# Software-pipelining the adaLN front and the windowed attention of a two-layer encoder trunk on eight cores

### What is the reference?

```python
def rmsnorm(t, w):
    tf = t.astype(jnp.float32)
    tf = tf * lax.rsqrt(jnp.mean(tf * tf, axis=-1, keepdims=True) + EPS)
    return (tf * w.astype(jnp.float32)).astype(t.dtype)

def sliding_window_attention(h, positions, w_in, w_out, sinks):   # 16 q heads, 2 kv heads of 64
    ...
    q = apply_partial_rope(q, cos, sin)
    k = apply_partial_rope(k, cos, sin)
    ...
    scores = jnp.einsum("bnqkgd,bnskd->bnkgqs", q, kb,
                        preferred_element_type=jnp.float32) * (ATTN_HEAD_DIM ** -0.5)
    scores = jnp.where(valid[None, :, None, None, None, :], scores, -jnp.inf)
    sink = sinks.astype(jnp.float32).reshape(1, 1, ATTN_KV_HEADS, ATTN_GROUP, 1, 1)
    m = jnp.maximum(jnp.max(scores, axis=-1, keepdims=True), sink)
    p = jnp.exp(scores - m)
    probs = p / (jnp.sum(p, axis=-1, keepdims=True) + jnp.exp(sink - m))
    o = jnp.einsum("bnkgqs,bnskd->bnqkgd", probs.astype(vb.dtype), vb)
    return o.reshape(B, S, ATTN_Q_DIM) @ w_out

def reference(...):
    c_act = jax.nn.silu(c)
    for i in range(DEPTH):
        mod = c_act @ ada_w[i] + ada_b[i]
        sh1, sc1, g1, sh2, sc2, g2 = [m[:, None, :] for m in jnp.split(mod, 6, axis=-1)]
        h = rmsnorm(x, norm1_w[i]) * (1.0 + sc1) + sh1
        y = attention (layer 0) or the gated recurrence (layer 1)
        x = x + g1 * y
        h = rmsnorm(x, norm2_w[i]) * (1.0 + sc2) + sh2
        x = x + g2 * conv_ffn(h, ffn_w_in[i], ffn_conv_w[i], ffn_conv_b[i], ffn_w_out[i])
    return rmsnorm(x, final_norm_w)
```

### What does the change do?

All of it lies in the program's first part. The second half of x is loaded from SyncE's queue and the first from ScalarE's. Fourteen matmuls on ones run before the broadcast of positions. The matmuls of modulation jobs 1 to 3 stand before the pieces that need only earlier input tiles; job 4 moves from after the output of unit 1 to before the scores of unit 1, job 5 to before the scores of unit 3. ScalarE copies only v out of PSUM; k and q are rotated by VectorE straight from PSUM (`rotate_from`), and a semaphore tells when a bank has been read. Projection tiles 6 and 7 of q both stand before the scores of unit 2, which stand before the turning of unit 0, so that scores are issued two units ahead.

```diff
             q0_unit = CHUNK
-            s_rows_f, s_bcast, s_bcast_used = (sem(f"unit_{n}") for n in (
-                "rows_cast", "rows_broadcast", "broadcast_read"))
-            s_xscaled, s_x_rest = sem("unit_x_scaled"), sem("x_rest_landed")
+            s_rows_f, s_bcast, s_xscaled = (sem(f"unit_{n}") for n in ("rows_cast", "rows_broadcast", "x_scaled"))
+            s_bcast_used, s_x_rest = s_bias_ready, s_valid
             ROWS_PS, COLS_PS = bank(6), bank(7)
-            COLS_LATE = bank(2)
+            s_qread = sem("unit_q_read")
+            WARM = 14
...
                 sp.dma_start(rows_i, rows_in).then_inc(s_pos, 16)
+                load_x(sp, 1, s_x_rest)
+                setup.sync_ident(sp)
+
+            def load_x(eng, i, landed):
                 half = KT * FIRST_WIN // 2
                 xf = x[:].rearrange("p k n -> p (k n)")
-                for i in range(2):
-                    sp.dma_start(xf[:, i * half:(i + 1) * half], x_first[:, i * half:(i + 1) * half])\
-                        .then_inc((s_x, s_x_rest)[i], 16)
-                setup.sync_ident(sp)
+                eng.dma_start(xf[:, i * half:(i + 1) * half], x_first[:, i * half:(i + 1) * half]).then_inc(landed, 16)
...
 
+            def unit_q_ps(tp):
+                ps = pair[2 if tp == 1 else 1][:].rearrange("p (t n) -> p t n", t=2)[:, :, 0:FIRST_Q]
+                return ps.rearrange("p t (c n) -> p c t n", n=CHUNK)
+
             def unit_scores(tp):
...
 
-                            pe.wait_ge(s_kq, T_Q + 1 + (n - T_Q - 4) + (n >= T_Q + 6) * 2)
+                            pe.wait_ge(s_qread, 1 if n < T_Q + 6 else 3)
                     while fresh[0] <= ks[-1]:
...
                     if tp == 0:
-                        pe.wait_ge(s_kq, T_V + 1)
+                        pe.wait_ge(s_kq, 1)
                     else:
...
                     if tp == 0:
-                        pe.wait_ge(s_kq, T_Q + 4)
+                        pe.wait_ge(s_qread, 2)
                     else:
...
                 setup.tensor(pe)
+                for _ in range(WARM):
+                    pe.matmul(bank(2)[:, 0:P], ones[:], ones[:], start=True, stop=True)
                 pe.wait_ge(s_rows_f, 1)
...
                 pe.wait_ge(s_cond, 1)
-                for b in range(KT // 2):
-                    ada.rows(pe, b, ROWS_PS)
-                    if b == 0:
-                        pe.wait_ge(n_attn.log_ready, 1)
-                    ada.row_columns(pe, b, COLS_PS)
-                    new = range(2 * b, 2 * b + 2)
-                    for n in range(T_K, T_Q + 2 * b if b < 3 else T_Q + 2):
-                        piece(n, new if n < T_Q + 2 * (b - 1) or b == 0 or b == 3 else range(0, 2 * b + 2))
+                ada.rows(pe, 0, ROWS_PS)
+                pe.wait_ge(n_attn.log_ready, 1)
+                ada.row_columns(pe, 0, COLS_PS)
+                for n in (T_K, T_V):
+                    piece(n, range(0, 2))
+                ada.rows(pe, 1, ROWS_PS)
+                ada.row_columns(pe, 1, COLS_PS)
+                for n in (T_Q, T_Q + 1):
+                    piece(n, range(0, 2))
+                for n in range(T_K, T_Q + 2):
+                    piece(n, range(2, 4))
+                ada.rows(pe, 2, ROWS_PS)
+                ada.row_columns(pe, 2, COLS_PS)
+                for n in (T_Q + 2, T_Q + 3):
+                    piece(n, range(0, 4))
+                for n in range(T_K, T_Q + 2):
+                    piece(n, range(4, 6))
+                ada.rows(pe, 3, ROWS_PS)
+                piece(T_Q + 2, range(4, 6))
+                ada.row_columns(pe, 3, COLS_PS)
+                piece(T_Q + 3, range(4, 6))
+                for n in range(T_K, T_Q + 4):
+                    piece(n, range(6, 8))
                 pe.wait_ge(s_ident, 16)
                 pe.wait_ge(ada.mod_ready, ada.made_by_job(3))
-                pe.wait_ge(s_kq, T_V + 1)
+                pe.wait_ge(s_kq, 1)
                 for c in range(FIRST_CHUNKS):
...
                 ins.then_inc(s_vT, 1)
-                piece(T_Q + 2, new)
-                piece(T_Q + 3, new)
                 piece(T_Q + 4, range(KT))
...
                 piece(T_Q + 5, range(KT))
+                ada.rows(pe, 4, ROWS_PS)
                 scores(1)
                 piece(T_Q + 6, range(KT))
-                turn(0)
-                output(0)
                 piece(T_Q + 7, range(KT))
+                ada.row_columns(pe, 4, ROWS_PS)
                 scores(2)
+                turn(0)
+                output(0)
+                pe.wait_ge(ada.mod_ready, ada.made_by_job(4))
+                ada.rows(pe, 5, ROWS_PS)
+                scores(3)
                 turn(1)
                 output(1)
-                ada.rows(pe, 4, ROWS_PS)
-                scores(3)
+                ada.row_columns(pe, 5, ROWS_PS)
                 turn(2)
                 output(2)
-                pe.wait_ge(s_kq, T_Q + 7)
-                ada.row_columns(pe, 4, COLS_LATE)
-                ada.rows(pe, 5, ROWS_PS)
                 turn(3)
                 output(3)
-                ada.row_columns(pe, 5, COLS_LATE)
...
 
-                def copy_tile(n):
-                    ws.wait_done(act, n)
-                    src = unit_tile_bank(n)
-                    if n < T_Q:
-                        act.activation((k1_raw, vT1)[n][:], src[:, 0:win], ACT.Copy).then_inc(s_kq, 1)
-                    else:
-                        act.activation(q1[:, :, n - T_Q], by_chunk(src[:, 0:FIRST_Q]), ACT.Copy).then_inc(s_kq, 1)
-
                 def copy_turned(tp):
...
 
+                load_x(act, 0, s_x)
                 setup.scalar(act)
...
                         act.activation(cos1[:], cos1[:], ACT.Sin, bias=half_pi[:, 0:1], scale=-1.0).then_inc(s_rope, 1)
-                for n in (T_K, T_V, T_Q, T_Q + 1):
-                    copy_tile(n)
+                ws.wait_done(act, T_V)
+                act.activation(vT1[:], unit_tile_bank(T_V)[:, 0:win], ACT.Copy).then_inc(s_kq, 1)
+                ws.hi_to(act, T_Q + 5)
                 act.wait_ge(s_vT, 1)
...
                     .then_inc(s_vwin, 1)
-                ws.hi_to(act, T_Q + 4)
-                copy_tile(T_Q + 2)
-                copy_tile(T_Q + 3)
-                ws.hi_to(act, T_Q + 6)
-                copy_tile(T_Q + 4)
-                exponents(0)
                 ws.hi_to(act, T_Q + 7)
-                copy_tile(T_Q + 5)
+                exponents(0)
+                ada.copy_row(act, 4, ROWS_PS)
                 exponents(1)
-                copy_tile(T_Q + 6)
                 copy_turned(0)
-                output_hi(0)
-                copy_tile(T_Q + 7)
                 exponents(2)
+                output_hi(0)
                 copy_turned(1)
-                output_hi(1)
-                ada.copy_row(act, 4, ROWS_PS)
+                ws.hi_to(act, T_AO)
+                ada.copy_row(act, 5, ROWS_PS)
                 exponents(3)
+                output_hi(1)
                 copy_turned(2)
+                ws.hi_to(act, T_AO + 1)
                 output_hi(2)
-                ws.hi_to(act, T_AO)
-                ada.copy_row(act, 5, ROWS_PS)
                 copy_turned(3)
-                ws.hi_to(act, T_AO + 1)
+                ws.hi_to(act, T_AO + 2)
                 output_hi(3)
...
 
+                def rotate_from(ps, raw, swapped, flat, c, s, read):
+
+                    st.add(dve.tensor_tensor(swapped, ps, s, ALU.mult))
+                    st.add(dve.tensor_tensor(raw, ps, c, ALU.mult))
+                    st.wait()
+                    if read is not None:
+                        dve.sem_inc(read, 1)
+                    st.link(dve.stream_shuffle(flat, flat, swap))
+                    dve.tensor_tensor(raw, raw, swapped, ALU.add).then_inc(s_rot, 1)
+
                 def reduce_angle(dst, src, unit):
...
                 def rotate_q(tp):
-                    dve.wait_ge(s_kq, T_Q + 2 * tp + 2)
+                    ws.wait_done(dve, T_Q + 2 * tp + 1)
                     if tp >= 2:
...
                     c, s = (by_chunk(t[:, q0_unit:]).unsqueeze(2).to_broadcast(shape) for t in (cos1, sin1))
-                    rotate(dve, st, q1[:, :, 2 * tp:2 * tp + 2],
-                           flat.rearrange("p (c t n) -> p c t n", c=FIRST_CHUNKS, t=2), flat, c, s)
+                    rotate_from(unit_q_ps(tp), q1[:, :, 2 * tp:2 * tp + 2],
+                                flat.rearrange("p (c t n) -> p c t n", c=FIRST_CHUNKS, t=2), flat, c, s, s_qread)
...
                         st.link(dve.tensor_scalar(sin1[:], sin1[:], vec[:, C_SIGN:C_SIGN + 1], None, ALU.mult))
-                dve.wait_ge(s_kq, 1)
-                rotate(dve, st, k1_raw[:], k1_swap[:], k1_swap[:], cos1[:], sin1[:])
-                ws.lo_to(dve, T_Q + 4)
+                ws.wait_done(dve, T_K)
+                rotate_from(unit_tile_bank(T_K)[:, 0:win], k1_raw[:], k1_swap[:], k1_swap[:], cos1[:], sin1[:], None)
                 rotate_q(0)
```

(96 more changed lines are left out.)

### Where does the old version spend its time?

One profiled execution on the slowest core, in us unless ns is written; L12 is line 12 of the kernel. 1 busy time (PEld: TensorE's weight loads), 2 busy tenths in 40 slices (PEclk: granted clock), 3 DMA queues, 4 the chain that ended last, 5 costly groups with the idle time before them and its releaser, 6 DMA issues.

```text
span 670.7 us, 11563 instructions; the slowest of 8 cores (654.7 to 670.7 us)
## 1 busy us (share of the span) xinstructions
PE 580.9 (87%) x4688; PEld 546.5 (81%) x4688; DVE 419.2 (63%) x762; ACT 292.9 (44%) x563; POOL 11.5 (2%) x14
## 2 busy tenths in 40 slices
PE   6568765678879999999999889879997899999992
PEld 3357763466769999999999879879997799999992
DVE  4552766232379989899898676657985645533332
ACT  5351453541355555555555678961233131111122
POOL 1010100010000000000000000000000000000000
PEclk9678977689769999999999979999988899999997
DMA  8978301787846989899656425369955989998801
GB/s 237 338 264 266 129 0 61 221 283 243 256 168 226 315 293 307 288 296 311 205 187 207 153 73 180 111 214 308 317 214 193 363 262 305 341 356 273 301 25 35
DMA packets 36252, 153.03 MB, mean 228 GB/s; under 512 B 3937, under 2 KB 5473, under 8 KB 30050
## 3 DMA queue, kind: packets, MB, share of 16 engines
q1 hardware_dynamic: 36194, 152.24, 68.8%
HBM read 151.70 MB, written 0.52 MB: 227 GB/s over the span
## 4 chain that ended last, share of the span: by engine, by line
PE 69%; DVE 12%; ACT 9%; DMA 6%; issue 2%; DVEq 0%; ACTq 0%; SPq 0%
PE ps L445 25%; PE ps L454 17%; PE ps L1535 8%; DMA w_raw<-in_w 6%; PE ps L1530 6%; PE ps L649 3%; PE ps L515 3%; DVE w_hi_lo L415 2%; PE ps L598 2%; ACT w_hi_lo L410 1%; ACT unit_probs L1195 1%; PE ps L531 1%; PE ps L1139 1%; ACT L657 1%; DVE AT L1927 1%
## 5 line engine op out<-in xcount | busy, mean ns | idle before, releaser
L445 PE MATMUL ps<-in_hi_lo,w_hi_lo 128*128 128x234 f32 (+3 forms) x1488 | 193.8, 292 | 24.2 <-DVE w_hi_lo L415 8.0
L445 PEld LDWEIGHTS ps<-in_hi_lo,w_hi_lo 128*128 128x128 f32 x1488 | 187.5, 204 | 28.2 <-issue 9.3
L415 DVE TENSOR_TENSOR w_hi_lo<-w_raw,w_hi_lo 128x1024 fp32r<-128x1024 f32 x96 | 115.8, 1224 | 42.2 <-ACT w_hi_lo L410 42.2
L410 ACT ACTIVATE w_hi_lo<-w_raw 128x1024 fp32r<-128x1024 f32 x100 | 102.9, 1049 | 21.1 <-DMA w_raw<-in_w 21.1
L454 PE MATMUL ps<-in_full,w_late 128*128 128x130 f32 x832 | 101.1, 280 | 3.2 <-DVE in_full L675 3.2
L454 PEld LDWEIGHTS ps<-in_full,w_late 128*128 128x128 f32 x832 | 98.5, 195 | 3.5 <-issue 3.3
L1574 ACT ACTIVATE ua<-ps,vec 128x232 f32<-128x232 f32 (+1 forms) x44 | 22.0, 501 | 133.8 <-PE ps L454 63.9
L1535 PE MATMUL ps<-g_hi_lo,w_hi_lo 128*128 128x232 f32 x528 | 62.5, 274 | 1.1 <-DVE g_hi_lo L1606 1.1
L1535 PEld LDWEIGHTS ps<-g_hi_lo,w_hi_lo 128*128 128x128 f32 x528 | 60.6, 192 | 1.5 <-issue 1.4
L1616 DVE SCALAR_TENSOR_TENSOR ua<-ps,vec,ua 128x232 f32<-128x232 f32 (+1 forms) x44 | 17.7, 403 | 42.7 <-ACT ua L1574 42.4
L1530 PE MATMUL ps<-g_full,w_late 128*128 128x128 f32 x352 | 42.5, 275 | 0.0
(11 more groups left out here) (204 smaller groups left out, 668.9 us busy)
## 6 DMA issues: line engine op xcount, KB each, us to landing
w_raw<-in_w SPq DMA_DIRECT2D x108, 512.0 KB, 5.7
w_late<-in_w SPq DMA_DIRECT2D x82, 512.0 KB, 8.3
ada_raw<-in_ada_rows SPq DMA_DIRECT2D x20, 1024.0 KB, 9.8
ada_raw<-in_ada SPq DMA_DIRECT2D x16, 1024.0 KB, 7.4
ada_late_raw<-in_ada SPq DMA_DIRECT2D x12, 1024.0 KB, 7.3
x<-in_x_first SPq DMA_DIRECT2D x2, 640.0 KB, 6.8
out<-x SPq DMA_DIRECT2D x2, 256.0 KB, 2.4
vec<-in_vec SPq DMA_DIRECT2D x1, 176.0 KB, 9.5
```

The lines of the kernel that those rows point to most:

```text
L410: act.activation(w_hi[n % W_RING], self.raw(n), ACT.Copy).then_inc(self.hi_ready, 1)
L415: eng.tensor_tensor(w_lo[n % W_RING], self.raw(n), w_hi[n % W_RING].bitcast(F32), ALU.subtract).then_inc(ready, 1)
L445: ins = pe.matmul(ps, a[s][:, k], b[:, k, cut], start=(k == 0 and j == 0), stop=(k == KT - 1 and j == 2))
```

### What were the times without the change?

| | us |
|---|---|
| time, median of three | 679.35 |
| lowest, highest | 668.49, 685.21 |
| the profiled execution's own time | 672.37 |
| its span, slowest core (core 5) | 670.7 |
| spans of all cores | 654.7 to 670.7 |
| PE, DVE, ACT busy | 580.9, 419.2, 292.9 |
| mean DMA rate | 228 GB/s |

### What happened to the run time?

Run time went up by 1.3%.

| | before | after |
|---|---|---|
| median | 673.92 us (4 runs) | 676.78 us (4 runs) |
| lowest | 667.45 us | 674.75 us |
| ratio, slowest core | | 1.0126, 95% interval 1.0087 to 1.0164 |
| the profiled execution's own time | 672.37 us | 678.24 us |
| its span, slowest core | 670.7 us (core 5) | 676.6 us (core 6) |

So the time lies above the forecast range, and the change cost 1.3% where 3% was forecast as a gain.

What follows compares the result with a forecast made beforehand. No engine bound 70 to 134 us, a serial ladder; VectorE would become the nearest bound there, PE from 228 us. 14 + 2 + 4 = 20 us off 672.4 gave 652, plus 1 for clock: 653 us, range 641 to 667.

Steps and rivals of the forecast that it cites:

- The front, forecast at 2 us less: Before 70 us: earlier row matmuls, the value tile copied sooner and x loaded from two queues save 2 us.
- The attention part, forecast at 14 us less: From 70 to 134 us: fewer serial waits, scores two pairs ahead, roughly 50 us instead of 64.
- 12 us for one unit's filling and draining: Attention part: about 12 us to fill and drain one pair, added to VectorE's 38.0 us busy time.
- the nearest limit: Attention part: VectorE, busy 38.0 us, becomes the nearest bound after the change.
- The rotation out of PSUM, counted as no dearer: Attention part: VectorE's rotation reads PSUM, replacing eight copies of projected tiles, with its busy time still counted as 38.0 us.
- The loads, forecast at 4 us less: Weight loads after attention: job 4 some 25 us sooner lets weights stream earlier, recovering 4 of 29.8 us.
- That PE passes on whole what is won ahead of it: From 228 us: PE is busy 150.6 of 151 us, so earlier gains reach the end whole.
- The way to a slower end that was named: Attention part: tiles 6 and 7 wait for PSUM reads, clock stays low, loads late; 678 us, chance of slower 0.04.

### Why was the prediction wrong?

The forecast was 653 us, from 14 us won in the attention part, 2 us in the front and 4 us in the loads, all passed on to the end. The measured ratio on the slowest core is 1.0126 (1.0087 to 1.0164). The main cause that the gain is missing: the change has two halves that cancel. Run by itself, the front half (x's first half from a second queue, matmuls on ones, row matmuls ahead of other pieces) made the cores' spans longer by 6.2 us, 667.0 against 660.8; the attention half by itself made them shorter by 3.0 us, 657.8 against 660.8 (spans of cores at the usual clock, that is with a mean granted clock above 0.905). In the profiled executions these cores show the same sum stage by stage, 662.0 us after and 662.7 before. With the gain gone, the slowest core came out 1.3% slower because it ran at a lower granted clock, 0.882 against 0.91 and more on the usual cores, as the last point tells.

- **The front, forecast at 2 us less: wrong in sign, 5.7 us more up to the fourth modulation step.** 2.8 us came from x. Its first half was issued at 0.74 us beside the table of vectors, which then landed 6.02 us after its issue instead of 2.01, and the first ScalarE work waits for the table, not for x. With x back on one queue the table landed at 2.7 to 3.2 us, and the first modulation step came at 21.0 us instead of 23.2. By the Trainium skill (DMA: Bandwidth & Descriptors, Issuing engines are not separate DMA queues), loads issued from several engines run on the same 16 DMA engines and interleave; the trace agrees, 2.01 against 6.02 us for the same table. The other 3.0 us came from the new order of PE's work: from the first to the fourth modulation step it took 44.0 us with this order and x on one queue, and 41.4 with the old front. Where it is lost was read from the traces: the pieces of q tiles 0 and 1 were put ahead of those of k and v, but the weights of these two tiles are split only behind job 1's inputs, those of q tile 1 in part by GpSimd in 2.46 us, so PE stood 4.0 us for VectorE's part of one tile and 0.6 for GpSimd's of the next. With the old order PE waited 2.7 us there. The prediction looked at which inputs a piece needs, and not at when ScalarE and VectorE, in their own order, split that piece's weights.
- **The attention part, forecast at 14 us less: the mechanism was right, the size was not.** From the fourth modulation step to the output projection it was 71.7 us before and 66.9 after, 4.8 less. The stretch from the first scores on gave 6.0, and 1.2 went ahead of it. The forecast added VectorE's busy time, 38.0 us, and 12 us for one unit's filling and draining, and both terms fell short. What stands behind the last scores alone took 21.1 us before and 20.5 after, since maxima, exponentials, normalising, turning and output of the last unit follow one another whatever is issued ahead. In these 20.5 us the change put in 1.9 of its own: it makes the high part of the second output tile 7 us sooner (124.05 against 131.48 us on core 5), GpSimd then splits that tile just as VectorE normalises the last unit, and this takes 3.15 us instead of 1.23, on all eight cores. And VectorE, which had been taken for the nearest limit and was busy 41.1 of the 64 us from 70 to 134, still stood 10.7 us for scores (7.2 before), 7.1 at one place: the two last projection tiles wait for a PSUM read and then run 8.14 us ahead of the third scores. With those scores between the two tiles the wait was 3.5 us, and the stretch took 1.8 us less.
- **The rotation out of PSUM, counted as no dearer: right.** Its two multiplications took 0.69 and 0.68 us on 128 x 512, as from SBUF. It replaced nine copies, of k and of eight q tiles, where the forecast counted eight.
- **The loads, forecast at 4 us less: 1.8 us in the output projection, of which the next stage gave back 0.7.** The step that failed is that job 4, done earlier, would bring the weights forward. It was done 21 us sooner, DMA did run at 152 GB/s from 70 to 95 us instead of 46, and the queue's longest stand fell from 35.8 to 19.6 us, but these were not the loads that the projection waits for. Those stand in the queue behind row pieces whose slots come free only with job 6 and 7, in the projection itself; the wait behind job 6 was 9.32 us after and 9.56 before. With job 8's pieces moved one tile back this wait went and one of 9.2 us behind job 7 came. With job 9's moved too the projection took 39.2 us instead of 42.1.
- **That PE passes on whole what is won ahead of it: right.** Everything behind the third down product of the feed-forward part took 440.6 us before and 440.0 after.
- **The way to a slower end that was named** (PE waits for the PSUM read, a low clock, late loads, 678 us) gave nearly the right time, and by luck more than by its mechanism. The waits it names exist, but the stretch with them got shorter, and the front, which it does not name, was the loss. A low clock did set the slowest core, but not as it was argued: the kernel before has such cores too.
- **The metric is the slowest core.** After, the slowest core had a mean granted clock of 0.882 and a span of 676.6 us; the slowest at the usual clock had 669.1, against 670.7 before, where all eight were at the usual clock. Core 6 and its neighbour 7 were granted 0.81 between 64 and 224 us where the other six had full speed. At the third down product these two were 8.3 and 5.9 us behind the mean of the six. Core 7 lost nothing more; core 6 lost 6.2 us more, most of it from 449 to 468 us, where PE waited 2.6 us for a weight tile (0.9 on core 5) and its clock stood at half for 7 us. Another run of the changed kernel had six cores between 0.885 and 0.893 and took 675.3 us. So the 1.3% goes with such cores, and the stage table does not explain it. The change is not needed for them: on the chip where the halves were run they were 22 of the 56 core spans of the kernel before, 18 of 48 with the attention half alone, 12 of 32 with the front half alone, and 22 and 18 of 48 with the changed kernel when x was back on one queue and when job 8's pieces were moved. On another chip, where every core was at 0.82 to 0.89 with the kernel before too, the changed kernel with the third scores moved, which took 1.8 us off one stretch, had a ratio of 0.9951 (0.9912 to 0.9991), so there the slowdown did not show. What brings the lower clock stays open, and on the chip of the halves even the usual cores had 0.921 with the attention half and 0.926 before.

### What carries over to other kernels?

When the issue order of one engine is changed, check for each moved piece when every other engine, in its own order, has made that piece's operands; here weights split by other engines came later than the inputs that the move was meant to use, and a tile split sooner struck the last unit's normalising. Before a load is put on a second queue, ask what is waited for first: here a 4 us later table cost more than an early x could give. For a ring of buffers in an ordered queue, find the consumer that frees the slot in front of the load that is waited for, since freeing others sooner only fills earlier idle time.

### What did the runs show of the hardware?

In these traces a VectorE instruction with both inputs in SBUF is stretched while GpSimd splits a weight tile, and one with an input in PSUM is not. VectorE from 74 to 80 us, core 5 after:

```profile
76.03 0.68 DVE L1290 TENSOR_TENSOR unit_q<-ps,unit_cos 128x512 f32<-128x512 f32 x1
...
77.65 1.42 DVE L1295 TENSOR_TENSOR unit_q<-unit_q,unit_q_swap 128x512 f32<-128x512 f32 x1
```

GpSimd in the same trace:

```profile
76.15 2.38 POOL L415 TENSOR_TENSOR w_hi_lo<-w_raw,w_hi_lo 128x1024 fp32r<-128x1024 f32 x1 [34.15 <-ACT w_hi_lo L410]
125.17 2.34 POOL L415 TENSOR_TENSOR w_hi_lo<-w_raw,w_hi_lo 128x1024 fp32r<-128x1024 f32 x1 [46.65 <-ACT w_hi_lo L410]
```

The multiplication out of PSUM keeps its 0.68 us beside GpSimd's 2.38. The addition inside SBUF, 0.69 us elsewhere, takes 1.42 and ends 0.5 us after GpSimd. At 125.44 us the last unit's normalising takes 3.16 us in the chain, 1.9 more than the 1.23 us of the other units, and ends 1.1 us after GpSimd. Before, the same delay struck a rotation, which multiplied inside SBUF, and not the last unit's normalising. VectorE before, a multiplication of core 5 and the last normalising of core 6:

```profile
74.03 2.77 DVE L907 TENSOR_TENSOR unit_q<-unit_q,unit_cos 128x512 f32<-128x512 f32 x1
```

```profile
125.13 1.23 DVE L1334 TENSOR_TENSOR unit_probs<-unit_probs,unit_inv_den 128x1024 f32<-128x1024 f32 x1
```

So on core 5 the change took 2.1 us off a multiplication of the first rotation (2.77 against 0.68), put 0.7 on its addition, and put 1.9 on the last ladder, through which the chain runs. All eight cores show 3.15 or 3.16 us with the attention half in the kernel, and 1.22 or 1.23 without it; no run takes the delay away by itself, so what it is worth at the end is not shown. By the Trainium skill (SBUF — State Buffer, Who interferes with whom), a VectorE instruction with two SBUF inputs contends with a GpSimd instruction that reads SBUF, over a port pair that is an exclusive lock; the trace agrees, with the numbers above.
